# A shorter run-ahead for the w_in and w_out loads of a decoder layer

## What was changed

A block with a number below BLK_UP (40), one of w_in or w_out, now waits for the end of the block six places before it in PE's order, and not for the one nine places before, which had its buffer. The ring keeps its nine buffers and the blocks their places in it. Blocks 4 to 8 load without such a wait, as before, and those of w_up and w_down wait as before.

```diff
             def load_w(b):
...
                 if b >= NR:
-                    eng.wait_ge(s_unit, LAST[b - NR])
+
+                    eng.wait_ge(s_unit, LAST[b - (6 if b < BLK_UP else NR)])
                 eng.dma_start(out=RING[b % NR], in_=src).then_inc(s_w[b % NR], 16)
```

## The program it belongs to

```python
def mixer(h, ...):
    proj = einsum('btd,de->bte', h, w_in)            # 2048 -> 3072: a | gate | xb
    u = a * sigmoid(gate)
    c = silu(head_layernorm(depthwise_causal_conv(concat([conv_hist, u])), ln_g, ln_b))   # 31 taps, 8 heads
    p = multiscale_pool(pool_hist, xb, ...)          # windows 2, 4, 8, 16, then w_pool
    return einsum('bte,ed->btd', concat([c, p]), w_out), ...
x = x + mixer(rmsnorm(x, norm_mix_g), ...)
a = relu(einsum('btd,df->btf', rmsnorm(x, norm_ffn_g), w_up))     # 2048 -> 8192
x = x + einsum('btf,fd->btd', a * a, w_down)
y = rmsnorm(x, final_norm_g)
```

## Where the time went without the edit

| what | value |
|---|---|
| timed runs | 1357.14, 1482.81, 1601.82 us |
| profiled execution | 1355.4 us, span of the slowest core 1354.4 us |
| busy: PE, DVE, ACT, POOL | 97%, 33%, 23%, 8% of the span |
| granted TensorE clock, 254 to 261 us / 261 to 268 us | 0.75 / 0.76 |
| DMA copies `arena<-arena`, median to land, whole run | 7.4 us (32 copies of 400 KB) |
| queue of GpSimd's loads | 89.73 MB, 40.9% of 16 DMA engines |

### Profiler output for the unedited kernel

How to read it: one execution, slowest core, us unless ns; L and a number is a source line. 1 busy time by engine, 2 the same in 40 slices (tenths; PEclk the granted TensorE clock), 3 DMA queues, 4 the chain that set the end, 5 groups by cost and what they waited for, 6 DMA issues and landing times.

```text
span 1354.4 us, 23375 instructions; the slowest of 8 cores (1350.2 to 1354.4 us)
## 1 busy us (share of the span) xinstructions
PE 1315.5 (97%) x9250; PEld 664.8 (49%) x9250; DVE 446.5 (33%) x795; ACT 316.4 (23%) x581; POOL 113.7 (8%) x205
## 2 busy tenths in 40 slices
PE   4999999799999999999999999999999999999997
PEld 1455454344444444444444444444444444445566
DVE  3696555544332221222212122121221212222366
ACT  3636475443341120000211000011100001111123
POOL 1111122000000000000000000000000000001000
PEclk9999999899999999999999999999999999999999
DMA  9997574777458434444343444434444344447024
GB/s 222 215 176 153 105 121 100 163 222 174 71 102 134 75 66 79 66 75 72 69 78 65 76 71 70 78 65 77 69 72 78 64 77 69 73 77 127 1 106 160
DMA packets 43755, 135.96 MB, mean 100 GB/s; under 512 B 4688, under 2 KB 13008, under 8 KB 43216
## 3 DMA queue, kind: packets, MB, share of 16 engines
q0 software_dynamic: 27024, 89.73, 40.9%
q1 hardware_dynamic: 16624, 44.73, 11.1%
HBM read 201.37 MB, written 12.11 MB: 158 GB/s over the span
## 4 chain that ended last, share of the span: by engine, by line
PE 94%; DMA 3%; DVE 1%; issue 1%; ACT 1%; SPq 0%; DVEq 0%; ACTq 0%; POOLq 0%
PE psum L642 35%; PE psum L652 26%; PE psum L479 10%; PE psum L593 9%; PE psum L665 8%; PE psum L562 2%; DMA arena<-arena 1%; DMA arena<-w_first 1%; PE psum L508 1%; PE psum L522 1%; PE psum L513 0%; PE psum L586 0%; DVE arena L1179 0%; PE psum L541 0%; PE psum L569 0%
## 5 line engine op out<-in xcount | busy, mean ns | idle before, releaser
L642 PE MATMUL psum<-arena 128*128 128x512 bf16 (+1 forms) x3072 | 472.9, 317 | 0.0
L652 PE MATMUL psum<-arena 128*128 128x512 bf16 (+1 forms) x2304 | 354.4, 317 | 0.0
L642 PEld LDWEIGHTS psum<-arena 128*128 128x128 bf16 x3072 | 230.4, 98 | 242.1 <-issue 1.1
L652 PEld LDWEIGHTS psum<-arena 128*128 128x128 bf16 x2304 | 172.9, 98 | 181.3
L873 ACT ACTIVATE arena<-arena 128x512 bf16<-128x512 f32 (+1 forms) x192 | 90.1, 500 | 733.4 <-DVE arena L1162 733.4
L1162 DVE SCALAR_TENSOR_TENSOR arena<-psum,arena 128x512 f32<-128x512 f32 (+1 forms) x192 | 97.1, 532 | 375.0 <-PE psum L642 369.7
L1135 DVE TENSOR_TENSOR arena<-psum,arena 128x512 f32<-128x512 f32 (+1 forms) x192 | 98.0, 533 | 340.4 <-PE psum L652 280.7
L479 PE MATMUL psum<-arena 128*128 128x512 bf16 (+1 forms) x944 | 152.4, 322 | 0.0
L665 PE MATMUL psum<-arena 128*128 128x128 bf16 (+2 forms) x1024 | 119.3, 279 | 1.0 <-ACT arena L873 1.0
L593 PE MATMUL psum<-arena 128*128 128x512 bf16 (+1 forms) x768 | 118.3, 317 | 0.3 <-DVE arena L1020 0.3
L479 PEld LDWEIGHTS psum<-arena 128*128 128x128 bf16 x944 | 75.6, 98 | 75.8 <-issue 2.2
(11 more groups left out here) (91 smaller groups left out, 515.8 us busy)
## 6 DMA issues: line engine op xcount, KB each, us to landing
arena<-w_up POOLq DMA_DIRECT2D x64, 512.0 KB, 5.2
arena<-w_down POOLq DMA_DIRECT2D x64, 512.0 KB, 5.1
arena<-arena SPq DMA_DIRECT2D x32, 400.0 KB, 7.4
arena<-w_in POOLq DMA_DIRECT2D x20, 512.0 KB, 10.6
arena<-xs SPq DMA_DIRECT2D x16, 512.0 KB, 10.8
arena<-w_out POOLq DMA_DIRECT2D x16, 512.0 KB, 16.2
arena<-xr SPq DMA_DIRECT2D x3, 2176.0 KB, 26.7
y<-arena SPq DMA_DIRECT2D x8, 640.0 KB, 3.2
```

The costliest lines, as they stand in the source:

```text
L642: ins = eng.matmul(bank(b, n), W16[slot][:, c, :], H2T[:, c, c0:c0 + n], start=(c == 0), stop=(c == 15))
L652: ins = eng.matmul(bank(b, n), W16[slot][:, f, :], AT[:, f, c0:c0 + n], start=(f == 0), stop=(f == 15))
```

## Measured

The kernel needs nearly the same time, 0.22% less.

The changed kernel took 0.9978 of the time of the kernel before, with a 95% interval of 0.9969 to 0.9986: 3.0 us of 1357. The medians of twelve runs each are 1355.01 us after and 1357.12 us before; executions in which one die ran at a lower clock are in these medians, and not in the ratio. The profiled execution took 1352.96 us, its slowest core 1351.9 us (1355.4 and 1354.4 us before). 1348 us was forecast.

A forecast was written before the change was run, and what follows sets the result against it. PE, busy for 97% of the span, was taken to carry the end. From 1355.4 to 1357.1 us, 6 us of hole and 3 us of clock, less 1 us that may stay, gave 1348 us, range 1342 to 1358.

The forecast's parts named there:

- where it acts: Before the last conv, PE idles 6.63 us until four copies land, which share the DMA engines with a burst of loads.
- No other move of the loads: Before the burst, each load already stands behind GpSimd work later than the block it would now wait for; no move expected.
- 6 us of the hole: PE's 6.63 us idle time ahead of the last conv closes nearly whole, 6 us, with copies landed by 243 us.
- 3 us of the clock: After the idle stretch, the granted clock of 0.76 stays up; projection, conv and norm together gain 3 us.
- 1 us of hole that may stay: Ahead of the last conv, 1 us of PE's idle time may remain, taken off the 9 us sum.
- the copies meet four blocks in place of seven: In the burst at 227 us, one w_in and two w_out stay; with one at 230.85 us, four blocks precede the copies.
- some 10 us of engine time gone means copies 10 us sooner: At the last head's copies, a 512 KB block costs 16 engines about 3.2 us, so some 10 us of rival work goes.
- near their usual 7 to 11 us: The last head's copies, landing in 14.7 us against a 7.4 us median over all heads, should land in 7 to 11 us.
- no stall from the later loads: The seventh w_out, waiting until 289.84 us, needed some 31 us later, should fit; at 47 us landing, PE stalls 16 us.

## Looking back

### Why the place was right and the size was not

**The main cause.** PE waited before the last conv for four copies of glu rows which share the DMA engines with weight loads, and the change took only part of these loads out of the copies' way: 6.0 blocks moved during the copies before it, 4.5 after it. So the copies took 19.2 and not 21.7 us on the slowest cores, PE's idle time fell from 5.9 to 3.6 us on the mean of the cores, and the kernel gained 3.0 us. With all w_out loads held until the copies had landed, the copies took 12.3 us, no core idled for them, and the kernel took 0.9948 of its time before, 7.0 us less.

**Right: where it acts.** The prediction named PE's one long idle stretch (the hole) of 6.63 us, its releaser (the copies) and the burst of loads on GpSimd as the cause. The run just told, with all w_out loads held, shows all three. No other move of the loads was forecast to matter, and the next largest waits of PE within the stretch stayed at 1.2 us and below.

The forecast was 1348 us: 6 us of the hole and 3 us of the clock, less 1 us of hole that may stay, a gain of 8 to 9 us.

**Wrong: "the copies meet four blocks in place of seven".** This step counted the blocks issued ahead of the copies and took the rest as out of their way. But the kernel before had two more blocks to come while the copies ran, and behind a queue of seven they landed after the copies. The windows of the two kernels show it (columns: length, busy time of PE, of its weight loads, of DVE, ACT and POOL with counts, granted clock, DMA share, GB/s). Before:

```profile
247.00:254.00 7.00, 0.99 (x12) 0.54 (x16) 0.34 (x2) 0.00 (x0) 0.45 (x1) 0.76 1.06 242
254.00:261.00 7.00, 7.00 (x103) 3.30 (x92) 3.32 (x3) 3.89 (x8) 0.00 (x0) 0.75 0.99 171
```

After:

```profile
247.00:254.00 7.00, 2.82 (x32) 1.22 (x33) 3.03 (x7) 0.00 (x0) 0.53 (x1) 0.75 1.04 211
254.00:261.00 7.00, 6.57 (x89) 3.18 (x82) 1.53 (x1) 4.76 (x11) 0.00 (x0) 0.76 0.07 13
```

Before, the copies had landed at 253 us and the DMA engines went on at a share of 0.99, 171 GB/s, for another 7 us. From 253 to 262 us GpSimd's queue moved 1.18 MB: 2.3 blocks landed behind the copies, and PE did not wait for them. After, the DMA engines were idle from 254 us on: the two late blocks had moved up into the copies' time, in place of the three taken out. Two runs confirm it. With the two late loads held until the copies had landed, the changed kernel's idle time fell to between 0 and 1.53 us, and it took 0.9959 of the time of before; with the same two held in the kernel before, PE still idled for 4.85 to 6.03 us, and one run took 1357.24 us, as without the hold.

**Wrong: some 10 us of engine time gone means copies 10 us sooner.** The forecast took 3.2 us for a block, and behind the copies a block did take about that (0.524 MB at 171 GB/s are 3.1 us). But with loads and copies side by side the engines moved 225 GB/s, at which a block takes 2.3 us; and some of the time that three blocks left was filled by other transfers of SyncE's, 0.22 MB or 1.0 us of them. Net, the copies became 2.4 us shorter for 1.5 blocks, 1.6 us a block. The term of the hole was 6 us and measured 2.3: half the blocks, at half the price.

The Trainium skill, page "DMA: Bandwidth & Descriptors", section "Queues, rings and completion order", says that a DMA engine takes turns between the queues that have work, packet by packet. The trace agrees in kind: copies that find a queue of blocks neither wait for all of it nor overtake it all. In the kernel before with its two late loads held, 5.8 blocks moved while the copies ran, and 1.36 MB of loads in the 10 us behind them, 1.05 MB of which were the two held: some 0.6 of a block issued ahead of the copies landed after them. What a turn costs, no run here shows.

**Wrong: copies "near their usual 7 to 11 us".** The 7.4 us were the median of one copy, from its own issue. The four together, with hardly a load beside them, took 12.3 us (11.5 to 13.2 us by core), 6.4 us of which went by while SyncE issued them. PE has 15.3 us of projections to cover them, so this alone would not have left a hole.

**Half right: the clock, 3 us.** The forecast took all of the low clock of the slowest core for a result of the hole, and expected it to go with the hole. For the conv the link is there. Before, each core's granted clock fell behind its hole, to means of 0.50 to 0.66 in the worst 4 us (0.50 is 1.2 GHz), and the conv took 5.2 to 6.9 us, where it takes 3.99 at full clock. After, six cores, idle for 3.1 to 3.6 us, kept 1.00; the two that idled for 4.07 and 4.18 us fell, and their convs took 5.67 and 6.86 us. On the mean that gave 1.7 us back. But these two have the longest spans, 1351.5 and 1351.9 us against 1347.9 to 1349.6 for the others, and the metric is the slowest core.

For the projection the reading was wrong. Its 9.42 us before are those of one core, the slowest; the other seven took 7.74 us. On that core the clock was back at 1.00 for six microseconds and fell a second time (columns: length, busy time of PE with count, granted clock, DMA share, GB/s):

```profile
258.00:259.00 1.00, 1.00 (x48) 1.00 1.08 175
263.00:264.00 1.00, 0.41 (x3) 1.00 0.00 0
266.00:267.00 1.00, 1.00 (x4) 0.50 0.00 0
```

In the microseconds before this fall PE ran the last norm's few matmuls, with waits of 0.2 to 0.4 us between them. With the three w_out loads ahead of the copies held, the same fall came on four cores that had no hole at all, so the hole is not needed for it; what decides on which cores it comes is open. After the change it came on none. From the slowest core before to the slowest after, the stretch from the conv's start to the end of this projection shrank by 1.0 us (1.7 us less in the projection, 0.7 us more in the conv) and the hole by 2.45 us, and PE came to the stretch 0.9 us later: 2.5 us of span.

**Right: no stall from the later loads.** The seventh w_out, issued at 287.39 us, met the residual loads (26.0 us for the large ones) and PE had no wait for w_out.

### What to carry to other kernels

To clear the way for an urgent transfer, count the bytes of other queues that move during it, those still to be issued among them, and not the requests queued ahead of it: what is cut from a long queue is replaced by what stood behind. Price a rival block by a trace with and without it, since two streams together can move more than one alone and engine times do not add up. A hole that is nearly closed on most cores may still set the time through the one core on which the clock falls.

### What had not been expected of the hardware

- Copies with hardly a load beside them did not fill the engines: 157 GB/s at a share of 0.79, against 225 GB/s at 1.04 with loads beside them. SyncE's issuing alone took 6.4 of the 12.3 us, which may be part of the reason. The first blocks beside the copies cost them less than the last: 1.2 us each from 0.2 to 3.5 blocks, 2.1 us each from 3.5 to 6.0.
- SyncE took 5.9 to 7.6 us to issue the four copies when no w_out was queued, and 2.5 to 3.8 us in the four kernels with them queued. No run takes this apart, so its cause stays open.
- Behind the last norm the granted clock fell to 0.50 with no wait of PE over 0.4 us in the six microseconds before it, on one core before the change and on four cores of one experiment.
